# Two thirds of the modulation moved into the stage of the mixing inputs, router weights held standing, and overflow loads issued during the last expert

### What does this kernel compute?

```python
for i in range(DEPTH):                      # DEPTH = 2, D_MODEL = 1024
    sh1, sc1, g1, sh2, sc2, g2 = split(silu(c) @ mod_w[i] + mod_b[i], 6)          # and the same of c_ctx
    h = rms_norm(x, norm1_g[i]) * (1 + sc1) + sh1
    x = x + g1 * mixer(h)                   # layer 0: RWKV-7 and attention; layer 1: Fourier
    h2 = rms_norm(x, norm2_g[i]) * (1 + sc2) + sh2
    x = x + g2 * moe_ffn(h2)
# inside rwkv7_mix, per direction (the work of "mixing_inputs")
w = exp(-A_DECAY_SCALE * sigmoid(w0 + tanh(wd) @ w2)); a = sigmoid(a0 + ad @ a2); g = sigmoid(gd) @ g2
kk = k * k_k; kk = kk * rsqrt(sum(kk * kk) + 1e-12)
# inside moe_ffn
scores = sigmoid(h @ router_w)              # 16 experts; one group of four, then two experts in it
y = swiglu(h, shared) + sum of weight * swiglu(h, expert) over the two chosen experts
```

### Which lines change?

Only the first 8 of the 24 blocks of the modulation are worked in its own stage, with the first of the four gains. The other 16 are worked in the stage of the mixing inputs: their weights come by GpSimd's queue into two buffers, TensorE does four blocks in each turn of j between its products, ScalarE copies the rows, and VectorE adds the bias and makes the other gains once at the end. The loops over j are written out on TensorE and ScalarE. In the router the weights (128x16) are stationary and the tokens stream past in up to 512 columns, into four groups of partitions; a matmul per token tile with a picking matrix, behind the first two tiles of turned tokens, adds the groups up and turns the scores. In the experts, the loads of the overflow loop wait for the next to last expert's use of the buffers and no longer for the stores.

```diff
+        self.silu = sb("mod_silu", [P, KD, 2])
...
+EARLY_BLOCKS, ALL_BLOCKS = 8, 24
...
 def modulation(kit):
 
     nc, a = kit.nc, kit.args
-    blocks = 24
+    blocks = EARLY_BLOCKS
...
-        cs = sb("mod_silu", [P, KD, 2])
+        cs = kit.silu
...
+            gains(kit, (0,), gain_step)
+            dve.wait_ge(gain_step, 2)
...
+        mod_w = [sb(f"mod_w{u}", (P, KD, 512)) for u in range(2)]
+        mod_row, mod_bias, pick = sb("mod_row", (P, 512)), sb("mod_bias", (P, 96, 2)), sb("pick", (P, 2))
+        mod_ps = st.enter_context(nc.psum_tensor("mi_mod_ps", [P, 2, BANK], F32))
...
             for n, (s, e) in enumerate(SEGS):
                 mm = nc.tensor.matmul(ps[:, n, 0:e - s], lhsT, rhs[:, s:e], start=True, stop=True)
             return mm
+
+        def rows_of(pe, j, u):
+            pe.wait_ge(mod_w_in[u % 2], j * 32 + 16 * (u // 2 + 1))
+            if u or j:
+                pe.wait_ge(row_copied, j * 4 + u)
+            for k in range(KD):
+                group = k % 4
+                mm = nc.tensor.matmul(mod_ps[32 * group:32 * group + 2, 0, :], kit.silu[:, k, :], mod_w[u % 2][:, k, :], start=k < 4, stop=k >= KD - 4)
+            mm.then_inc(rows_summed, 1)
+
+        def columns_of(pe, j, u):
+            pe.wait_ge(row_copied, j * 4 + (u + 1))
+            for q in range(4):
+                at = j * 32 + 8 * u + 2 * q
+                t = nc.tensor.matmul(mod_ps[:, 1, at:at + 2], mod_row[:, q * P:(q + 1) * P], pick[:], start=True, stop=True)
+            t.then_inc(rows_turned, 1)
+
+        def copy_row(act, j, u):
+            act.wait_ge(rows_summed, j * 4 + (u + 3))
+            if u or j:
+                act.wait_ge(rows_turned, j * 4 + u)
+            nc.scalar.activation(mod_row[:], mod_ps[:, 0, :], ACT.Copy).then_inc(row_copied, 1)
+
+        @block.gpsimd
+        def _(pool):
+            pool.dma_start(mod_bias[:], a["mod_bias"][:, :, :]).then_inc(mod_small_in, 16)
+            pool.dma_start(pick[:], a["pick"][:, :]).then_inc(mod_small_in, 16)
+            with pool.Fori(0, (ALL_BLOCKS - EARLY_BLOCKS) // 2) as i:
+                for u in range(2):
+                    pool.wait_ge(rows_summed, i * 2 + (u + 1))
+                    pool.dma_start(mod_w[u][:], a["mod_w"][:, :, bass.ds(i * 1024 + (EARLY_BLOCKS + u) * 512, 512)]).then_inc(mod_w_in[u], 16)
 
         @block.sync
         def _(sp):
@@ -475,11 +521,17 @@
 
         @block.tensor
         def _(pe):
+            pe.sem_inc(rows_summed, 2)
             pe.wait_ge(low_ready, 2)
-            with pe.Fori(0, 4) as j:
+            pe.wait_ge(mod_cleared, 2)
+            pe.wait_ge(mod_small_in, 32)
+            for j in range(4):
                 pe.wait_ge(squared, j + 1)
                 product(pe, psa, kit.head_ones[:], tmp).then_inc(norm_ps, 1)
                 pe.wait_ge(rows_in, j * 96 + 96)
+                if j:
+                    columns_of(pe, j - 1, 3)
+                rows_of(pe, j, 0)
                 for d in range(2):
                     half = slice(64 * d, 64 * d + 64)
                     if d:
@@ -490,20 +542,25 @@
                     else:
                         pe.wait_ge(norm_read, j + 1)
                     product(pe, psa, a2[half, :], ad[half, :]).then_inc(iclr_ps, 1)
+                    columns_of(pe, j, d)
+                    rows_of(pe, j, 1 + d)
                 pe.wait_ge(decay_sig, j * 2 + 2)
                 product(pe, psb, g2[:], gd).then_inc(gate_ps, 1)
+                columns_of(pe, j, 2)
+                rows_of(pe, j, 3)
                 pe.wait_ge(rk_ready, j + 1)
                 pe.wait_ge(iclr_sig, j * 2 + 2)
                 product(pe, psa, kit.head_ones[:], tmp).then_inc(bonus_ps, 1)
                 pe.wait_ge(bonus_read, j + 1)
                 pe.wait_ge(gate_read, j + 1)
+            columns_of(pe, 3, 3)
...
-            with act.Fori(0, 4) as j:
+            for j in range(4):
...
                 nc.scalar.activation(q[:], q[:], ACT.Exp, scale=-0.5).then_inc(rooted, 1)
+                copy_row(act, j, 0)
...
                     nc.scalar.activation(kinds[d][:, 4, :], v[:], ACT.Copy).then_inc(v_copied, 1)
+                    copy_row(act, j, 1 + d)
                 act.wait_ge(gate_ps, j + 1)
                 nc.scalar.activation(gate_out[:], fb, ACT.Copy).then_inc(gate_read, 1)
+                copy_row(act, j, 3)
...
         def _(dve):
+            for u in range(2):
+                nc.vector.memset(mod_ps[:, u, :], 0.0).then_inc(mod_cleared, 1)
...
+            dve.wait_ge(mod_small_in, 32)
+            dve.wait_ge(rows_turned, ALL_BLOCKS - EARLY_BLOCKS)
+            nc.vector.tensor_tensor(kit.mod[:, 4 * EARLY_BLOCKS:, :], mod_ps[:, 1, 0:8 * (ALL_BLOCKS - EARLY_BLOCKS)].rearrange("p (c v) -> p c v", v=2),
+                                    mod_bias[:, 4 * EARLY_BLOCKS:, :], ALU.add).then_inc(cols_kept, 1)
+            dve.wait_ge(cols_kept, 1)
+            gains(kit, (1, 2, 3), gain_step)
+            dve.wait_ge(gain_step, 6)
...
+        score_part = hid[:, :, :].rearrange("p f t -> p (f t)")
...
         @block.tensor
         def _(pe):
-            pe.wait_ge(s_in, 64)
+            pe.wait_ge(s_in, 80)
+            pe.wait_ge(cleared, 1)
+            for i, (s, e) in enumerate(segs):
+                for k in range(KD):
+                    group = 32 * (k % 4)
+                    mm = nc.tensor.matmul(ps[group:group + EXPERTS, 5 + i, 0:e - s], rw[:, k, :], h[:, k, s:e], start=k < 4, stop=k >= 4)
+                mm.then_inc(part_ps, 1)
             for t in range(T):
-                for k in range(KD):
-                    mm = nc.tensor.matmul(ps_s[:, t, :], h[:, k, lo + t * P:lo + (t + 1) * P], rw[:, k, :], start=k == 0, stop=k == KD - 1)
-            mm.then_inc(scored, 1)
-            for t in range(T):
+                if t == 2:
+                    pe.wait_ge(part_kept, len(segs))
+                    for m in range(T):
+                        mm = nc.tensor.matmul(ps_s[:, m, :], score_part[:, m * P:(m + 1) * P], pick[:], start=True, stop=True)
+                    mm.then_inc(scored, 1)
                 if t >= 2:
                     pe.wait_ge(row_kept, t - 1)
                 for k in range(KD):
@@ -1670,9 +1750,13 @@
 
         @block.scalar
         def _(act):
-            act.wait_ge(scored, 1)
-            nc.scalar.activation(sc[:], ps_s, ACT.Sigmoid).then_inc(scores_ready, 1)
+            for i, (s, e) in enumerate(segs):
+                act.wait_ge(part_ps, i + 1)
+                nc.scalar.activation(score_part[:, s - lo:e - lo], ps[:, 5 + i, 0:e - s], ACT.Copy).then_inc(part_kept, 1)
             for t in range(T):
+                if t == 2:
+                    act.wait_ge(scored, 1)
+                    nc.scalar.activation(sc[:], ps_s, ACT.Sigmoid).then_inc(scores_ready, 1)
...
+            nc.vector.memset(ps[:, 5:8, :], 0.0).then_inc(cleared, 1)
+            dve.wait_ge(s_in, 80)
...
+            sp.wait_ge(x_turned, EXPERTS - 1)
+            sp.wait_ge(up_ps, 2 * (EXPERTS - 1))
             sp.wait_ge(y_ps, EXPERTS - 1)
-            for u in range(2):
-                sp.wait_ge(y_stored[u], 48 * EXPERTS // 2)
             sp.sem_inc(o_stored, 1)
             n = overflow(sp)
             with sp.Fori(0, n) as j:
...
+    pick_expert = (i[:, None] % 32 == np.arange(EXPERTS)[None]).astype(f)
```

More of the change, by code:

```diff
@@ L87, in __init__, with gains @@
         self.head_ones = sb("head_ones", [P, P])
+EARLY_BLOCKS, ALL_BLOCKS = 8, 24
+def gains(kit, which_ones, step):
+    nc = kit.nc
+    for at in which_ones:
+        layer, which = divmod(at, 2)
+        for v in range(2):
+            c0 = layer * 48 + (1, 4)[which] * KD
+            g = kit.cols[:, col(("norm1", "norm2")[which], layer * KD):][:, 0:KD]
+            nc.vector.scalar_tensor_tensor(out=kit.gain[:, at, :, v], in0=kit.mod[:, c0:c0 + KD, v], scalar=1.0, in1=g,
+                                           op0=ALU.add, op1=ALU.mult).then_inc(step, 1)
 def modulation(kit):
     nc, a = kit.nc, kit.args
-    blocks = 24
+    blocks = EARLY_BLOCKS
     with Stage(nc) as st:
@@ L420, in mixing_inputs @@
         ka_rest = sb("ka_rest", (P, 4))
+        mod_w = [sb(f"mod_w{u}", (P, KD, 512)) for u in range(2)]
+        mod_row, mod_bias, pick = sb("mod_row", (P, 512)), sb("mod_bias", (P, 96, 2)), sb("pick", (P, 2))
+        mod_ps = st.enter_context(nc.psum_tensor("mi_mod_ps", [P, 2, BANK], F32))
+        mod_w_in = [sem(f"mod_w_in{u}") for u in range(2)]
+        mod_small_in, mod_cleared, rows_summed, row_copied, rows_turned, cols_kept, gain_step = (
+            sem(s) for s in ("mod_small_in", "mod_cleared", "rows_summed", "row_copied", "rows_turned", "cols_kept", "gain_step"))
         psa = st.enter_context(nc.psum_tensor("mi_psa", [P, 3, BANK], F32))
@@ L513, in _ @@
                 nc.scalar.activation(q[:], q[:], ACT.Exp, scale=-0.5).then_inc(rooted, 1)
+                copy_row(act, j, 0)
                 for d in range(2):
```

(16 more changed lines are left out.)

### What does the profiler show before the change?

How to read it: one execution, slowest core, us unless ns; L and a number is a source line. 1 busy time by engine, 2 the same in 40 slices (tenths; PEclk the granted TensorE clock), 3 DMA queues, 4 the chain that set the end, 5 groups by cost and what they waited for, 6 DMA issues and landing times. The chain is left out here.

```text
span 5025.6 us, 57550 instructions
## 1 busy us (share of the span) xinstructions
PE 4191.0 (83%) x23346; PEld 3079.9 (61%) x23346; DVE 1696.5 (34%) x2720; ACT 814.1 (16%) x1298; POOL 393.4 (8%) x489
## 2 busy tenths in 40 slices
PE   6698337999999993788888679899996788899994
PEld 2485116888888881455555564577775465377773
DVE  1432655655655552334444321011110532001112
ACT  0212440000011002323232021100000302100000
POOL 0000001100100100300000001300000100300001
PEclk7799557999999996879888879999998798999996
DMA  9322442010001004900000310466662211286654
GB/s 372 110 85 89 131 134 91 26 37 29 26 26 39 26 5 132 354 19 2 1 1 1 138 52 9 154 245 223 212 224 97 85 34 52 82 283 242 242 183 164
DMA packets 286014, 560.31 MB, mean 111 GB/s; under 512 B 18016, under 2 KB 118880, under 8 KB 282976
## 3 DMA queue, kind: packets, MB, share of 16 engines
q1 hardware_dynamic: 246288, 415.05, 24.1%
q0 software_dynamic: 39504, 142.01, 7.4%
HBM read 409.78 MB, written 147.23 MB: 111 GB/s over the span
## 5 line engine op out<-in xcount | busy, mean ns | idle before, releaser
L1921 PEld LDWEIGHTS experts_ps<-experts_xt,experts_wg 128*128 128x128 f32 x2176 | 329.3, 194 | 37.8 <-issue 24.7
L1921 PE MATMUL experts_ps<-experts_xt,experts_wg 128*128 128x192 f32 (+2 forms) x2176 | 342.4, 317 | 11.9 <-DMA experts_wg<-in_moe_gate 9.8
L761 PE MATMUL ms_ps<-ms_inv_t,ms_t 128*128 128x128 f32 x1920 | 349.4, 276 | 0.0
L1921 PE MATMUL experts_ps<-experts_xt,experts_wu 128*128 128x192 f32 (+2 forms) x2176 | 331.1, 310 | 0.8 <-DMA experts_wu<-in_moe_up 0.7
L1921 PEld LDWEIGHTS experts_ps<-experts_xt,experts_wu 128*128 128x128 f32 x2176 | 322.7, 190 | 1.2 <-DMA experts_wu<-in_moe_up 1.2
L760 PE MATMUL ms_ps<-ms_t,ms_inv_t 128*128 128x128 f32 x1600 | 319.5, 281 | 0.1
L761 PEld LDWEIGHTS ms_ps<-ms_inv_t,ms_t 128*128 128x128 f32 x1920 | 280.3, 192 | 0.0
L760 PEld LDWEIGHTS ms_ps<-ms_t,ms_inv_t 128*128 128x128 f32 x1600 | 242.3, 191 | 29.4 <-issue 28.4
L1950 PE MATMUL experts_ps<-experts_wd,experts_hid 128*128 128x512 f32 x512 | 251.6, 649 | 1.8 <-issue 1.8
L846 DVE TENSOR_TENSOR ms_t<-ms_ps,ms_level_mask 128x512 f32<-128x512 f32 x280 | 192.7, 688 | 173.1 <-PE ms_ps L727 167.7
L727 PE MATMUL ms_ps<-ms_inv,ms_am 128*128 128x128 f32 x1920 | 249.9, 281 | 0.0
(11 more groups left out here) (335 smaller groups left out, 6447.6 us busy)
## 6 DMA issues: line engine op xcount, KB each, us to landing
experts_wg<-in_moe_gate SPq DMA_DIRECT2D x34, 2048.0 KB, 8.9
experts_wu<-in_moe_up SPq DMA_DIRECT2D x34, 2048.0 KB, 14.0
experts_wd<-in_moe_down SPq DMA_DIRECT2D x34, 2048.0 KB, 10.4
mod_w<-in_mod_w SPq DMA_DIRECT2D x24, 2048.0 KB, 18.2
steps<-mi_kinds SPq DMA_DIRECT2D x80, 320.0 KB, 4.3
ms_data<-steps SPq DMA_DIRECT2D x20, 1280.0 KB, 5.8
xb<-at_zero POOLq DMA_DIRECT2D x44, 512.0 KB, 21.7
yb<-at_zero POOLq DMA_DIRECT2D x44, 512.0 KB, 57.2
```

The lines of the kernel that those rows point to most:

```text
L761: mm = nc.tensor.matmul(bank(l, 2)[:, at], t1[l][:, u, :], inv_t[d][l][:, u, :], start=True, stop=True)
L1921: mm = nc.tensor.matmul(to[:, f, 0:cols], w[:, k, at], xt[:, k, 0:cols], start=k == 0, stop=k == KD - 1)
```

### How fast was the old version?

| | |
|---|---|
| median of 3 runs | 5040.39 us (5039.34 to 5041.98) |
| profiled execution, its own time | 5027.27 us |
| its span | 5025.6 us |
| TensorE busy | 4191.0 us, 83% |
| VectorE busy | 1696.5 us, 34% |
| ScalarE busy | 814.1 us, 16% |
| mean granted TensorE clock | 0.881 of full |
| DMA, mean over the span | 560.31 MB, 111 GB/s |

### Faster or slower?

The edit saved 2.8% of the run time.

The kernel after the change takes 4897.51 us (median of 4 runs, 4892.13 to 4905.25) against 5039.86 us before (4 runs, 5035.19 to 5041.98): a ratio of 0.972 with a 95% interval of 0.9703 to 0.9737, so 142 us less, between 133 and 150.

The account below looks back on a forecast made before the run. The three parts were taken to act in stages with different limits, the first bound by its weight loads, and summed as -94 + 33 - 45 - 27 = -133 us, giving 4907 us, range 4885 to 4933 us.

Parts of the forecast that it names:

- The first stage: Modulation's own stage: bound by its weight loads, so with eight blocks left it ends about 94 us earlier, all on the path.
- The mixing inputs: Stage receiving the moved modulation blocks: grows by about 33 us, from 10 us at the start, 15 us row loads, 8 us TensorE.
- The first term: Start of the mixing inputs: nothing begins until loads have landed, and two more blocks (4 MB) cost about 10 us.
- The second: Turns of the mixing inputs: row loads behind stores are delayed 4 to 6 us by a 2 MB block, three times, about 15 us.
- TensorE's delay in each turn: Mixing inputs: only the block ahead of the first decay product delays the chain, 2 us in each turn, 8 us.
- The routers: Router scores of both layers: standing weights and four groups take layer 0 from 34.3 to some 9 us; 45 us saved for both.
- The overflow: Overflow loop of the experts: with tokens and weights already there about 4 us stay, saving 13 us per layer, 27 us in both.
- The strongest counter-case: Mixing inputs: modulation work breaks up the chain, every turn takes 43 us more, giving 5056 us; slower by over 0.2% got 0.01.

### Why was the prediction nearly right, and which of its terms were not?

The prediction was 4907 us, 133 us less than before; measured were 4897.5 us, 142 us less, inside its range of 4885 to 4933 us. The main cause of the outcome is that work bound by loads and by short passes was taken off the path in three places. Made alone, the modulation's move took the kernel from 5039.7 to 4977.8 us, the standing router weights to 4980.8 us and the early overflow loads to 5010.3 us. By the stages of those three kernels these parts are 55, 51 and 27 us. They add up to 134 us, and the stages of the full change to 140 us, so no interaction beyond the spread between executions shows.

The total missed by 9 us. The forecast took the gain in the first stage 8 us too large, the cost in the mixing inputs 5 us too large and the gain in the routers 6 us too small. Without regard to their sign these are 19 us; that they cancelled in part is luck.

- **The first stage, predicted -94 us, measured -85.6 us.** The forecast was that the stage is bound by the loads of its weights, and that what is taken out is gained in full. That held for the 16 blocks taken out. The size was off through a miscount. The row at 48.7 us, which the prediction took for the eighth block, is the sixth; the eighth was kept at 61.5 us, which would have made the term 81 us. Of the other 4 us 3.6 came because the eighth block, with no later loads beside it, was kept at 57.95 us. By then the stage was no longer bound by its loads: between 50 and 58 us the DMA engines moved next to nothing (busy 0.02, then 0.00), and TensorE worked off the last two blocks, at a granted clock of 0.50 up to 52 us.
- **The mixing inputs, predicted +33 us, measured +27 us (28.0 us from the stage's first DMA issue).** The forecast was 10 us at the start, 15 us for row loads that stand behind the stores and beside the blocks, and 8 us for TensorE. The first term held: the first operation came 10.8 us later relative to the stage's start. The second had the right mechanism and was a little small. SyncE's queue issued the last ten stores of a turn, which the next rows stand behind, in 15.9 us for 9.7 us, three times: 18.8 us. With 14 of the 16 later weight loads left out and all matmuls kept, the ten stores took 9.7 us again and the stage 311.4 us for 331.5 us. So this is the price of the traffic, not of the matmuls. (VectorE's idle time ahead of the three turns grew by 21.4 us, more than the turns did, because its own last operation of a turn came 1.1 us earlier on average.)
- **TensorE's delay in each turn, predicted 2 us, four times.** The delay was there and near the forecast: the added work put the second direction's operands 1.6 us later in each turn, 6.3 us in all. The step that failed is what the sum leaves out. ScalarE's loop was written out, and the prediction put that at nothing. In the loop the wait for VectorE sat ahead of a table load of 1.28 us; written out it sits behind, and the load runs while ScalarE would wait. With that change alone the stage took 297.3 us for 304.5 us, and the second direction's operands came after 48.3 us for 50.1 us: 1.8 us a turn, 7.3 us in all. Then 10.8 + 18.8 + 6.3 - 7.3 = 28.6 us, and the row loads and the stage's end gave back 0.5 us, for 28.0 us measured. TensorE's loop was written out as well and was never run alone; whatever that does is in the 1.6 us.
- **The routers, predicted -45 us, measured -51 us.** The forecast of 9 us for layer 0's scores with the picking was met (6.82 + 2.30 us). It left out what stands behind. The turning of the tokens used to begin at a low clock (0.61 over its first 4.7 us), its first 24 passes taking 4.54 us. Now it runs at 1.00, and 16 passes take 1.97 us. From the scores' start to the shared expert's first product it was 47.8 us before and is 20.4 us now, 27.3 us less where 25 were forecast. In layer 1 the same stretch went from 39.0 to 15.9 us, 23.1 us less for 20.
- **The overflow, predicted -27 us, measured -27 us.** The first product follows the last copy after 4.1 us for 17.2 us, as forecast, and with this part alone 13.4 and 13.7 us were gained in the two layers.

The strongest counter-case, a chain of the mixing inputs broken up by 43 us in each turn, did not come near: a turn took 76.7 to 80.1 us for 72.1 us, 5 to 8 us more.

On the side-by-side groups: with the router's part made alone, layer 0's scores took 18.99 us with all eight matmuls in one group and 6.07 us with four groups, 3.1 times less (6.82 us in the full change, 2.8 times less), although the granted clock was lower with four groups (0.73 and 0.65) than with one (0.91). The Trainium skill, in "TensorE: Matmul & The Clock Gate", Part 3 on packing small matmuls, states that matmuls of few output rows run at the same time when each output lies in its own group of 32 partitions, and gives 2.38 times for three such tiles; the trace agrees in kind, with four.

On the table load: its row is 1.28 us long in every turn. The Trainium skill, in "ScalarE: Activation LUTs", section "What ACT_TABLE_LOAD costs", measured about 1283 ns, the same for every set, and a drain of about 1380 ns beside it. The trace agrees on the first figure. A second gap of that size stands nowhere beside the load here: with ScalarE's loop written out the load began at 510.76 us, right at the end of the sigmoid (509.43 and 1.32 us), and in the kernel before the first exponential at 514.01 us followed the load that began at 512.71 us.

### What carries over to other kernels?

Moving loads out of a stage that they bound was worth their full time here, and what it costs is read in the stage that takes them: not in its mean bandwidth (148 GB/s here) but in the stretches where its own transfers are waited for, here the start and the row loads behind the stores. For a matrix with few output columns try it on the standing side, with partial sums in separate groups of 32 partitions; here each of the two gave about half of 27.7 us. Where ScalarE changes tables in a loop, look on which side of the wait the table's load stands; here eight loads of 1.28 us, moved into the time of the waits, gave 7.2 us in all. A step that only rewrites a loop needs a term in the sum too. And before a wait of one engine is priced, follow the path: VectorE's idle time grew by 21.4 us here where the turns grew by 18.1.

### What did the runs show of the hardware that was not expected?

After 21 us of idle time TensorE was busy for 34.28 of 34.30 us with 128x16 passes, and yet the granted clock stood at 0.50, its lower level of 1.2 GHz, the whole time. Passes of up to 512 columns over the same data, after the same idle time and in one group of partitions, ran at 0.91 on average over 19.0 us. Being busy by the profile is not what raised the clock here.

SyncE issued ten stores of 320 KB in 15.9 us while another queue loaded 2 MB blocks, the longest single issue of the stage taking 7.1 us, and in 9.7 us with those loads left out, none over 1.13 us. So the added traffic showed as longer issuing, ahead of the loads that stood behind in the same queue.

Untouched code of 2.03 ms, the scan and the attention, took 2024.1 to 2041.2 us from one execution to the next, at a granted clock of 0.89 or 0.90. So a pair of profiles can't be compared by its spans to better than some 17 us; the touched stages have to be compared one by one.
